# A transformer block on eight cores: reciprocal square root by Newton steps on VectorE, or by Sqrt on ScalarE with a reciprocal on VectorE

### Which function is being tuned?

```python
def rms_norm(x, g):
    y = x * lax.rsqrt(jnp.mean(x * x, axis=-1, keepdims=True) + EPS)
    return y * g

def conv_ffn(h, w_up, w_dw, b_dw, w_down):
    u = causal_dwconv(h @ w_up, w_dw, b_dw)          # width 3
    val, gt = jnp.split(u, 2, axis=-1)
    return (jax.nn.gelu(gt) * val) @ w_down

def reference(...):
    ...
        h = rms_norm(x, g_pre_mix[l]) * (1.0 + sc_m) + sh_m
        y = token_mixer(h, ...)                      # attention, width-31 convolution, gates
        x = x + gt_m * rms_norm(y, g_post_mix[l])
        h = rms_norm(x, g_pre_ffn[l]) * (1.0 + sc_f) + sh_f
        y = conv_ffn(h, w_up[l], w_dw_ffn[l], b_dw_ffn[l], w_down[l])
        x = x + gt_f * rms_norm(y, g_post_ffn[l])
```

### Which lines change?

The two callers in the second phase go through a new function. The affine step stays on VectorE. The 14 VectorE instructions that follow it (a shift and a subtraction on the bits, then three Newton iterations of four instructions) give way to one Sqrt on ScalarE and one reciprocal on VectorE. The sums of squares are taken as before.

```diff
-        def rsqrt_dve(v, b_v, n):
-            ti, b_ti = rsi_rot.get()
-            y, b_y = rsf_rot.get()
-            t, b_t = rsf_rot.get()
-            ti, y, t = ti[:, 0:n], y[:, 0:n], t[:, 0:n]
-            S.op("dve", lambda e: e.tensor_scalar(out=ti, in0=v.bitcast(I32), scalar1=1, scalar2=None,
-                                                  op0=ALU.arith_shift_right), reads=[b_v], writes=[b_ti])
-            S.op("dve", lambda e: e.tensor_scalar(out=y.bitcast(I32), in0=ti, scalar1=-1, scalar2=0x5f3759df,
-                                                  op0=ALU.mult, op1=ALU.add), reads=[b_ti], writes=[b_y])
-            for _ in range(3):
-                S.op("dve", lambda e: e.tensor_tensor(out=t, in0=y, in1=y, op=ALU.mult), reads=[b_y], writes=[b_t])
-                S.op("dve", lambda e: e.tensor_tensor(out=t, in0=t, in1=v, op=ALU.mult), reads=[b_t, b_v], writes=[b_t])
-                S.op("dve", lambda e: e.tensor_scalar(out=t, in0=t, scalar1=-0.5, scalar2=1.5, op0=ALU.mult, op1=ALU.add),
-                     reads=[b_t], writes=[b_t])
-                S.op("dve", lambda e: e.tensor_tensor(out=y, in0=y, in1=t, op=ALU.mult), reads=[b_y, b_t], writes=[b_y])
-            return y, b_y
-
-        def rstd_from(srcs, eps):
-            n = len(srcs)
-            ssp, b_ssp = rsf_rot.get()
+        def rstd_pair(srcs, eps):
+            ssp, b_ssp = small2_rot.get()
             for s_, (ap_, bufs_) in enumerate(srcs):
                 S.op("act", lambda e, ap_=ap_, s_=s_, ssp=ssp: e.activation(out=junk[:], in_=ap_, func=AF.Square,
                                                                            accum_out=ssp[:, s_:s_ + 1]),
                      reads=bufs_, writes=[b_junk, b_ssp])
...
-            return rsqrt_dve(rp, b_rp, n)
+            rp, b_rp = small2_rot.get()
+            S.op("dve", lambda e, ssp=ssp, rp=rp: e.tensor_scalar(out=rp, in0=ssp, scalar1=1.0 / D, scalar2=eps,
+                                                                  op0=ALU.mult, op1=ALU.add), reads=[b_ssp], writes=[b_rp])
+            rq, b_rq = small2_rot.get()
+            S.op("act", lambda e, rp=rp, rq=rq: e.activation(out=rq, in_=rp, func=AF.Sqrt), reads=[b_rp], writes=[b_rq])
+            S.op("dve", lambda e, rq=rq: e.reciprocal(out=rq, in_=rq), reads=[b_rq], writes=[b_rq])
+            return rq, b_rq
```

More of the change, by code:

```diff
@@ L8 @@
 BF16 = mybir.dt.bfloat16
-I32 = mybir.dt.int32
 AF = mybir.ActivationFunctionType
@@ L365, in _build_nc @@
         tp_rot_i = [0]
[L367 to L370, removed]
-        def rsqrt_dve(v, b_v, n):
-            ti, b_ti = rsi_rot.get()
-            y, b_y = rsf_rot.get()
-            t, b_t = rsf_rot.get()
-            ti, y, t = ti[:, 0:n], y[:, 0:n], t[:, 0:n]
-            S.op("dve", lambda e: e.tensor_scalar(out=ti, in0=v.bitcast(I32), scalar1=1, scalar2=None,
-                                                  op0=ALU.arith_shift_right), reads=[b_v], writes=[b_ti])
-            S.op("dve", lambda e: e.tensor_scalar(out=y.bitcast(I32), in0=ti, scalar1=-1, scalar2=0x5f3759df,
-                                                  op0=ALU.mult, op1=ALU.add), reads=[b_ti], writes=[b_y])
-            for _ in range(3):
-                S.op("dve", lambda e: e.tensor_tensor(out=t, in0=y, in1=y, op=ALU.mult), reads=[b_y], writes=[b_t])
-                S.op("dve", lambda e: e.tensor_tensor(out=t, in0=t, in1=v, op=ALU.mult), reads=[b_t, b_v], writes=[b_t])
-                S.op("dve", lambda e: e.tensor_scalar(out=t, in0=t, scalar1=-0.5, scalar2=1.5, op0=ALU.mult, op1=ALU.add),
-                     reads=[b_t], writes=[b_t])
-                S.op("dve", lambda e: e.tensor_tensor(out=y, in0=y, in1=t, op=ALU.mult), reads=[b_y, b_t], writes=[b_y])
-            return y, b_y
-        def rstd_from(srcs, eps):
-            n = len(srcs)
-            ssp, b_ssp = rsf_rot.get()
+        small2 = sb(es, "small2", [128, 48], F32)
+        small2_rot = Rot([small2[:, 2 * i:2 * i + 2] for i in range(24)])
+        def rstd_pair(srcs, eps):
+            ssp, b_ssp = small2_rot.get()
             for s_, (ap_, bufs_) in enumerate(srcs):
@@ L928, in postnorm @@
                 pms = [psum[:, 2 * s * 512:(2 * s + 2) * 512] for s in range(2)]
-                rq, b_rq = rstd_from([(pms[s], [bk[2 * s], bk[2 * s + 1]]) for s in range(2)], EPS)
+                rq, b_rq = rstd_pair([(pms[s], [bk[2 * s], bk[2 * s + 1]]) for s in range(2)], EPS)
                 for s in range(2):
@@ L969, in _build_nc @@
                         tx_ = tiles_x[mt + 1]
-                        rq, b_rq = rstd_from([(tx_[0][0][:], [tx_[0][1]]), (tx_[1][0][:], [tx_[1][1]])], EPS)
+                        rq, b_rq = rstd_pair([(tx_[0][0][:], [tx_[0][1]]), (tx_[1][0][:], [tx_[1][1]])], EPS)
                         xas = [scale_xn(tx_[s][0], tx_[s][1], xn_rot, rq[:, s:s + 1], b_rq) for s in range(2)]
```

### What does the profiler show before the change?

The page is one execution under the profiler, slowest core; times in us unless marked ns, Lnnn a source line. Parts: engine busy times, 40 slices in busy tenths (PEclk is TensorE's granted clock), DMA queues, the critical chain, the costliest instruction groups (busy, mean ns, idle before and its releaser), DMA issues.

```text
span 3689.2 us, 60776 instructions; the slowest of 8 cores (3665.2 to 3689.2 us)
## 1 busy us (share of the span) xinstructions
PE 2554.5 (69%) x17744; PEld 1728.8 (47%) x17744; DVE 2368.7 (64%) x5685; ACT 1459.1 (40%) x3882; POOL 820.4 (22%) x1585
## 2 busy tenths in 40 slices
PE   1146876786687677668767764377777777778887
PEld 1124544454454445445444542255555555555554
DVE  0276665665665666666566632287788887877876
ACT  0123444343344434334343432144444444444443
POOL 0100000000000000000000001454555555545543
PEclk8567868777876877777687667698888888888877
DMA  9831000000000000110010004900000010000000
GB/s 162 171 49 35 22 14 35 35 1 35 35 1 35 35 30 6 35 35 1 35 35 24 12 23 90 145 24 24 24 24 24 27 44 24 24 24 24 24 24 24
DMA packets 45802, 138.09 MB, mean 37 GB/s; under 512 B 4128, under 2 KB 4256, under 8 KB 45344
## 3 DMA queue, kind: packets, MB, share of 16 engines
q0 software_dynamic: 20272, 43.52, 7.6%
q1 hardware_dynamic: 25200, 90.67, 7.0%
HBM read 142.57 MB, written 35.13 MB: 48 GB/s over the span
## 4 chain that ended last, share of the span: by engine, by line
PE 43%; DVE 19%; issue 13%; ACT 12%; DMA 8%; POOL 4%; DVEq 1%; ACTq 1%; SPq 0%; POOLq 0%
PE ps_all L878 9%; PE ps_all L736 6%; PE ps_all L532 5%; PE ps_all L663 4%; PE ps_all L923 4%; ACT sb_tg L751 3%; DVE sb_g L899 2%; POOL sb_g L896 2%; PE ps_all L673 2%; DMA sb_wa<-w_ada 2%; PE ps_all L562 2%; DVE sb_cacc L589 2%; PE ps_all L783 2%; PE ps_all L699 2%; DMA sb_wup<-w_up 2%
## 5 line engine op out<-in xcount | busy, mean ns | idle before, releaser
L878 PE MATMUL ps_all<-sb_h2T,sb_wup 128*128 128x256 bf16 x5632 | 732.6, 290 | 149.0 <-ACT sb_us L884 124.8
L589 DVE SCALAR_TENSOR_TENSOR sb_cacc<-sb_u,sb_dv,sb_cacc 128x256 f32<-128x256 bf16 x1920 | 780.8, 478 | 0.0
L878 PEld LDWEIGHTS ps_all<-sb_h2T,sb_wup 128*128 128x128 bf16 x5632 | 583.8, 104 | 306.6 <-issue 164.9
L896 POOL TENSOR_SCALAR sb_g<-sb_us,sb_colv 128x256 f32<-128x256 f32 x704 | 542.3, 770 | 0.7 <-ACT sb_us L887 0.2
L899 DVE SCALAR_TENSOR_TENSOR sb_g<-sb_us,sb_colv,sb_g 128x256 f32<-128x256 f32 x704 | 336.0, 477 | 127.8 <-POOL sb_g L896 123.1
L635 POOL TENSOR_TENSOR sb_cacc<-sb_cacc,sb_stA 128x256 f32<-128x256 f32 x32 | 28.1, 877 | 1747.7 <-DVE sb_stA L628 1747.7
L902 DVE SCALAR_TENSOR_TENSOR sb_g<-sb_us,sb_colv,sb_g 128x256 f32<-128x256 f32 x704 | 367.3, 522 | 76.2 <-DVE sb_g L899 3.7
L923 PE MATMUL ps_all<-sb_wdn,sb_pr 128*128 128x512 bf16 x1408 | 357.3, 388 | 70.6 <-DVE sb_pr L914 70.6
L889 POOL COPY sb_halo<-sb_us 128x2 f32<-128x2 f32 x704 | 202.1, 287 | 585.7 <-ACT sb_us L887 573.1
L884 ACT ACTIVATE sb_us<-ps_all 128x256 f32<-128x256 f32 x704 | 262.2, 372 | 140.9 <-PE ps_all L878 132.1
L911 ACT ACTIVATE sb_g<-sb_g 128x256 f32<-128x256 f32 x352 | 145.6, 414 | 400.7 <-DVE sb_g L902 400.6
(11 more groups left out here) (145 smaller groups left out, 3436.5 us busy)
## 6 DMA issues: line engine op xcount, KB each, us to landing
sb_xin<-x SPq DMA_DIRECT2D x32, 512.0 KB, 5.2
sb_xres<-x SPq DMA_DIRECT2D x32, 512.0 KB, 3.4
x1s<-sb_xres SPq DMA_DIRECT2D x32, 512.0 KB, 2.6
sb_x2in<-x1s SPq DMA_DIRECT2D x32, 512.0 KB, 4.0
out<-sb_x2in SPq DMA_DIRECT2D x32, 512.0 KB, 2.7
sb_wa<-w_ada POOLq DMA_DIRECT2D x6, 2048.0 KB, 23.4
sb_wup<-w_up POOLq DMA_DIRECT2D x32, 352.0 KB, 24.6
sb_win<-w_in POOLq DMA_DIRECT2D x3, 2048.0 KB, 57.2
```

The lines of the kernel that those rows point to most:

```text
L589: S.op(eng, lambda e, cc=cc, k=k, wcol=wcol: e.scalar_tensor_tensor(out=cacc[:, cc, :], in0=u[:, cc, k:k + T], scalar=wcol, in1=cacc[:, cc ...
L878: S.op("pe", lambda e, pu=pu, half=half, cch=cch, dc=dc, h2T=h2T: e.matmul(pu[:, half * T:(half + 1) * T], lhsT=wup[:, dc, cch * 128:(cch ...
L896: S.op("pool", lambda e, us=us, a=a, w0=w0, bc=bc: e.tensor_scalar(out=a[:], in0=us[:, 0:T], scalar1=w0, scalar2=bc, op0=ALU.mult, op1=ALU ...
```

### How fast was the old version?

| | before |
|---|---|
| time, median of 3 runs (lowest, highest) | 3735.25 us (3683.26, 3863.36) |
| profiled execution, its own time | 3690.69 us |
| span of its slowest core (all: 3665.2 to 3689.2) | 3689.2 us |
| TensorE (PE) busy | 2554.5 us, 69% |
| VectorE (DVE) busy | 2368.7 us, 64% |
| ScalarE (ACT) busy | 1459.1 us, 40% |
| GpSimd (POOL) busy | 820.4 us, 22% |
| mean granted TensorE clock of that core | 0.777 |

### What happened to the run time?

The kernel now needs 1.6% less time.

| | before | after |
|---|---|---|
| time, median of 10 runs each (lowest, highest) | 3738.41 us (3679.68, 3863.36) | 3619.45 us (3616.46, 3777.42) |
| ratio after to before | | 0.984 (95% interval 0.982 to 0.986) |
| profiled execution, its own time | 3690.69 us | 3619.19 us |
| mean granted clock, slowest core | 0.777 | 0.790 |

The ratio leaves out executions in which one die ran at a lower clock; they lift the median of before and hardly that of after, so the ratio, 1.6% or some 60 us, is the size of the effect, and not the difference of the medians. The kernel is faster, by a little less than 2%.

The account below looks back on a forecast made before the run. In the second half VectorE and TensorE were taken as closely matched, with VectorE's in-order queue held up. 43 us after the down-projection plus 27 us before the next tile gave 70 us (1.9%): likeliest 3650 us, range 3585 to 3730.

Parts of the forecast that it names:

- The main cause: Second half, 31 blocks: VectorE's chain from read to scaling falls from 5.0 to 2.3 us, 84 us in all as a ceiling.
- After the down-projection: 16 blocks after the down-projection: ScalarE's delay is free as TensorE sat idle 8.36 us; 2.7 us each, 43 us.
- Before the next tile: 15 blocks before the next tile: TensorE is running, three PSUM banks deep; half to all kept, some 27 us.
- the two terms given: ScalarE in each block: standing still 1.8 us and reloading the Gelu table 1.28 us, making its up-projection eviction 3.3 us later.
- The sum: Both places of the second half together: 70 us, 1.9%, with the first half staying as it is.
- The way to the other side: ScalarE's stop starves TensorE, its clock falls to half, 31 blocks lose 2 us each: about 3790 us; slower by over 2%: 0.06.

### Why was the prediction right?

The forecast was a gain of about 70 us or 1.9%, at 3650 us; measured were 1.6%, some 60 us, and a median of 3619.45 us.

**The main cause was named rightly.** The change is faster because VectorE's chain from the sum of squares to the scaling became shorter, twice in each tile of the second half. From the end of the read it had been put at 2.3 us in place of 5.0, from a chain of the first half that used Sqrt already; it measured 2.23 in place of 5.04. That this is the cause was shown by cutting VectorE's Newton iterations from three to one, with ScalarE left alone: the chains became as short, and the tile went from 81.8 to 77.1 us, at least as far as with the change (78.0 us).

**After the down-projection** all of it was to be kept, 2.7 us a tile. It was kept, and was a little smaller: the chain there shrank by 2.46 us, and the stretch behind it stayed at 15.0 us, with VectorE busy for 13.94 of 14.98 us before and after. The reload of Gelu's table is free there, as said: with the loads taken away the stretch took 15.08 us, as with them.

**Before the next tile** half to all of 2.7 us was to be kept, because TensorE would feel ScalarE's late evictions. The size was right, the way was not, so that the right size is in part luck. With this place alone changed the tile became 1.8 us shorter. Of the 2.58 us by which the chain shrank, 0.8 were given back; but it was VectorE that lost them, not TensorE. 0.47 us are waits for GpSimd, which had got its input late, as ScalarE waited and loaded (its idle time there went from 2.5 to 4.4 us). 0.29 us are VectorE's filter instructions themselves, which took longer with GpSimd at work beside them; they did so too with one Newton iteration and ScalarE left alone (12.66 us for 27 instructions in place of 12.37). The evictions were put at 3.3 us late (the two terms given, 1.8 and 1.28 us, add up to 3.1); the two right behind the root were 1.9 us late, since the reload of Gelu comes behind them, and only the next was 3.3 us late.

**The sum was 10 us too high.** In the full change the place after the down-projection gave 2.46 us a tile, 39 us and not 43, and the place before the next tile 1.8 us, 27 us as expected. The rest, 6 us, went in stretches that the change does not touch and for which the sum had no term, 5 of them in the steps in which TensorE sets the pace: they took 35.9 us in place of 35.6. With the place after the down-projection changed alone they took 35.1, so that this place alone gave 2.95 us a tile. These lengths follow the clock granted in the 8 us after TensorE's pause (0.68, 0.72 and 0.79).

**The time of 3650 us** lay high for another reason: the fall was taken from a level between the median of three runs of before (3735.25 us) and the fastest (3683.26 us). 3650 is 2.3% below the one and 0.9% below the other, so it was not "a little under 2%" off either. The fastest of ten runs of before took 3679.68 us, and 70 less would have been 3610 us.

**The way to the other side,** that ScalarE's stop with two loads starves TensorE in each block, did not come about: TensorE's waits for ScalarE's evictions fell from 125 to 86 us. Taking both table loads away from the full change, with the handoff kept and the root left out, gave 2.9 us a tile more (75.1 us), 2.55 of them the load inside VectorE's own two chains. So a load costs where VectorE waits for it, and the reloads of Gelu cost 0.4 us a tile at the most.

The Trainium skill, in "ScalarE: Activation LUTs", section "What ACT_TABLE_LOAD costs", gives about 1283 ns for the load and about 1380 ns more for a drain, 2.66 us for a switch. The trace agrees on the load, 1.28 us, and not on the rest: Sqrt began 1.29 us after its load had begun, the reload of Gelu's table began 0.02 us after the activation ahead of it had ended, and without the load each chain was 1.27 us shorter. Here a switch costs 1.28 us.

### What carries over to other kernels?

Where a serial chain of tiny operations stands in the queue of an engine that sets the pace, its length counts, and not its busy time: 14 operations on two columns held the queue for 4.7 us each time, of which 2.9 were work, and of 5.0 us by which two chains were cut 3.9 to 4.8 were kept. A handoff to another engine with a table load in it (2.2 us) beats these fourteen, but not one Newton iteration with its two set-up operations, which had the same length and left the other engine free. Then look at who feeds the pacing engine: the engine that takes over the work stops for the length of the handoff, and its consumers run dry one step later. Look also at what will now run beside the pacing engine: GpSimd's work, which had run beside the tiny operations, moved beside the filters and made them slower. And compare kernels by the period of the repeated tile, core by core: here it separated 0.3 us in 80.

### What was not expected of the hardware?

VectorE's instructions are not of a fixed length; they depend on GpSimd. In the kernel before, over all cores of the second half, the two-input Newton operations on 128 x 2 took 0.160 to 0.164 us whenever GpSimd was idle (796 of them), and 0.24 us on the mean and up to 0.42 while it was at work (1026). The second filter instruction on 128 x 256 took 0.483 to 0.489 us with GpSimd idle (953) and 0.52 on the mean, up to 0.60, beside it (2186); the product took 0.42 and 0.54 us on the mean. With one Newton iteration and a Sqrt added on ScalarE, GpSimd was idle during every one of the 744 two-input Newton operations, and none took over 0.164 us, though ScalarE was at work during 728 of them; they came at 0.27 us from start to start, and the chain took 4.43 us in place of 4.66. So it was GpSimd's standing still which helped, and not ScalarE's.

A TensorE pause of the same length was followed by different clocks: after some 9 us of pause, the mean granted clock of the next 8 us ran from 0.63 to 0.82 between tiles of one kernel, and from 0.68 to 0.79 between means of kernels, and moved the 35 us behind the pause by up to 0.8 us. As the granted clock is at one of two levels, 0.50 or 1.00, a mean of 0.63 or 0.82 says that the half level held for 5.9 or 2.9 of the 8 us. The Trainium skill, in "TensorE: Matmul & The Clock Gate", section "What's actually happening", has the chip watch activity in a window that runs freely, so that the moment of the rise depends on where in it the work begins. The spread between tiles agrees with that; no run here shows the window itself.
